# The merge's sigmoid gates projected inside the recurrence stage of a hybrid backbone layer

**Profile.** The page is one execution under the profiler, slowest core; times in us unless marked ns, Lnnn a source line. Parts: engine busy times, 40 slices in busy tenths (PEclk is TensorE's granted clock), DMA queues, the critical chain, the costliest instruction groups (busy, mean ns, idle before and its releaser), DMA issues.

```text
span 4330.7 us, 54690 instructions; the slowest of 8 cores (4294.0 to 4330.7 us)
## 1 busy us (share of the span) xinstructions
PE 3262.7 (75%) x18884; PEld 1551.6 (36%) x18884; DVE 1718.4 (40%) x2572; ACT 1582.3 (37%) x2185; POOL 1057.1 (24%) x982
## 2 busy tenths in 40 slices
PE   4655455416888888689788884699999999998990
PEld 2311122102344444334344443344444444444440
DVE  4456566552366666300233333422222222222124
ACT  5577766751066766433133331111111111111104
POOL 1001111115067776100233331112111111111111
PEclk8766677658999999699889985799999999999995
DMA  9501000005456676354434334699999999999979
GB/s 211 105 0 32 16 16 16 16 10 121 99 114 124 131 128 111 78 111 95 165 127 151 122 114 95 121 165 168 172 169 175 169 168 169 173 170 173 171 116 319
DMA packets 357602, 530.99 MB, mean 123 GB/s; under 512 B 138196, under 2 KB 192470, under 8 KB 352982
## 3 DMA queue, kind: packets, MB, share of 16 engines
q0 software_dynamic: 197120, 328.23, 45.3%
q1 hardware_dynamic: 160216, 199.27, 17.2%
HBM read 643.23 MB, written 120.13 MB: 176 GB/s over the span
## 4 chain that ended last, share of the span: by engine, by line
PE 62%; DMA 11%; DVE 8%; ACT 8%; issue 6%; POOL 2%; SPq 1%; another core or an unknown queue 1%; POOLq 1%; DVEq 0%; ACTq 0%
PE psum L1739 11%; PE psum L1720 10%; PE psum L1725 10%; PE psum L1166 5%; PE psum L419 4%; PE psum L1261 4%; PE psum L877 4%; DMA wm<-w_mod 3%; PE psum L893 3%; PE psum L1272 2%; PE psum L950 2%; DMA rpf<-rpbg 2%; DMA sgn<-sg_s 2%; PE psum L1292 2%; DVE I L560 2%
## 5 line engine op out<-in xcount | busy, mean ns | idle before, releaser
L1739 PE MATMUL psum<-WD,HT 128*128 128x512 bf16 x2048 | 476.5, 388 | 52.5 <-DMA WD<-w_exp_down 46.0
L1720 PE MATMUL psum<-XT,WG 128*128 128x512 bf16 x2048 | 485.3, 380 | 20.9 <-DVE XT L1767 20.8
L1725 PE MATMUL psum<-XT,WU 128*128 128x512 bf16 x2048 | 484.1, 379 | 0.0
L1758 ACT ACTIVATE SG<-psum 128x512 f32<-128x512 f32 x256 | 152.8, 597 | 788.8 <-PE psum L1720 780.2
L1782 DVE TENSOR_TENSOR HT<-psum,SG 128x512 bf16<-128x512 f32 x256 | 177.1, 692 | 659.8 <-PE psum L1725 656.0
L430 PE MATMUL psum<-XCB,wg 128*128 128x512 bf16 (+1 forms) x288 | 137.2, 517 | 290.7 <-ACT XCB L493 150.1
L877 PE MATMUL psum<-xnT,wq 128*128 128x512 bf16 (+1 forms) x1088 | 287.9, 392 | 68.9 <-DMA wq<-w_in 68.9
L419 PE MATMUL psum<-xnT,wl 128*128 128x512 bf16 (+1 forms) x1088 | 255.5, 400 | 83.1 <-ACT XIN L455 62.0
L1739 PEld LDWEIGHTS psum<-WD,HT 128*128 128x128 bf16 x2048 | 198.3, 99 | 278.8 <-issue 74.5
L1725 PEld LDWEIGHTS psum<-XT,WU 128*128 128x128 bf16 x2048 | 200.6, 98 | 242.1 <-issue 0.8
L1720 PEld LDWEIGHTS psum<-XT,WG 128*128 128x128 bf16 x2048 | 196.1, 98 | 252.8 <-issue 25.6
(11 more groups left out here) (195 smaller groups left out, 5325.4 us busy)
## 6 DMA issues: line engine op xcount, KB each, us to landing
WG<-w_exp_gate POOLq DMA_DIRECT2D x32, 2048.0 KB, 43.0
WU<-w_exp_up POOLq DMA_DIRECT2D x32, 2048.0 KB, 58.1
WD<-w_exp_down POOLq DMA_DIRECT2D x32, 2048.0 KB, 48.5
VT<-vall_s SPq DMA_DIRECT2D x128, 129.0 KB, 5.7
xin<-x SPq DMA_DIRECT2D x32, 512.0 KB, 8.2
CS<-cos_t SPq DMA_DIRECT2D x64, 256.0 KB, 2.9
CS<-sin_t SPq DMA_DIRECT2D x64, 256.0 KB, 4.0
sg_s<-SGB SPq DMA_DIRECT2D x16, 1024.0 KB, 6.1
```

Source lines behind the costliest of these rows:

```text
L1720: ins = e.matmul(banks[2 + u % 2][:, :], lhsT=wgv[:, k, fc * 128:(fc + 1) * 128], rhs=xtv[:, k, :], start=(k == 0), stop=(k == 7))
L1725: ins = e.matmul(banks[4 + u % 2][:, :], lhsT=wuv[:, k, fc * 128:(fc + 1) * 128], rhs=xtv[:, k, :], start=(k == 0), stop=(k == 7))
L1739: ins = e.matmul(banks[6 + hf][:, :], lhsT=HTv[:, f, s_ * 128:(s_ + 1) * 128], rhs=wdv[:, f % 8, hf * 512:(hf + 1) * 512], start=(f == 0), ...
L1758: e.activation(out=SG[u % 2], in_=banks[2 + u % 2][:, :], func=AF.Silu).then_inc(a_sg, 1)
```

**Timings so far.**

| | us |
|---|---|
| median of 3 runs | 4377.22 (4347.54 to 4592.45) |
| time of the profiled execution | 4332.24 |
| span of its slowest core | 4330.7 |
| spans of the 8 cores | 4294.0 to 4330.7 |

**Computes.**

```python
D_MODEL, SEQ, CTX_LEN = 1024, 4096, 256
xn = modulate(rms_norm(x), sh1, sc1)
yg, xr, q, k, v, gr, gn = split_in(xn @ w_in[l] + b_in[l])   # seven slices of 1024 columns
...
for d in range(2):                                           # RG-LRU, both directions
    r = sigmoid(blockdiag(xr, wa) + ba); i = sigmoid(blockdiag(xr, wi) + bi)
    a = exp(-LRU_C * r * softplus(-lam)); b = sqrt(1 - a * a) * (i * xr)
    h = a * h + b                                            # scan over 256 + 4096 tokens
y_rnn = h_lat * gelu(yg)
y_na = neighbourhood_attention(q4, k4, v4, kc4, vc4, na_rpb[l])
mix = sigmoid(gr) * (y_rnn @ w_proj_rnn[l]) + sigmoid(gn) * (y_na @ w_proj_na[l])
x = x + g1 * (mix @ w_out[l])
# then the router, the expert-choice mixture of experts and the final norm
```

**Patch.** The gates' stage is gone. Its 128 tiles are projected in the recurrence, in PSUM banks 4 to 7, with the 16 groups of weight columns loaded two per channel group by GpSimd's queue. TensorE makes three tiles after the first input projection; in the gate calls (., 0, 0) and (., 0, 1) it makes one after every second small tile, in the calls (., 1, 1) and (., 1, 0) four after the last small tile, always three tiles ahead of ScalarE, which evicts one after small tiles 2, 4, 6 and 8 of every call. Each evicted tile is stored by SyncE from a ring of three buffers (128 stores of 128 KB for 16 of 1 MB). To make room, the recurrence's product is written over GY rather than into YB, and its store moves from SyncE's queue to GpSimd's. The three projection weights and the modulation rows are loaded in the last head pair of the attention, over xnT, which is no longer read then; the product of Wo with the modulation moves to the first four slots of the projection stage.

```diff
@@ -337,7 +338,9 @@
         XCB = mem.sb("XCB", TE, BF16)
         GY = [mem.sb("GY%d" % i, NLAT, BF16) for i in range(2)]
         XIN = mem.sb("XIN", TE, BF16)
-        YB = mem.sb("YB", NLAT, BF16)
+        wgc = [mem.sb("wgc%d" % i, 8 * 128, BF16) for i in range(2)]
+        NSG = 3
+        SGT = [mem.sb("SGT%d" % i, 512, BF16) for i in range(NSG)]
         cwv = cw.rearrange("p (j k) -> p j k", k=4)
         lbv = lb.rearrange("p (d a j) -> p d a j", d=2, a=2)
         cnv = cneg.rearrange("p (d j) -> p d j", d=2)
@@ -354,6 +357,10 @@
         d_ix, d_ir, d_sc = sem("d_ixc"), sem("d_iroot"), sem("d_scan")
         q_h, d_yb = sem("q_hsum"), sem("d_yrnn")
         s_yr = sem("yr_out")
+        s_wgc = ring("wgc_in", 2)
+        s_sg = ring("sg_out", NSG)
+        p_gt, a_gt = sem("p_gate"), sem("a_gate")
+        NFB = 4
         LT = {}
 
         def lru_tiles(j):
@@ -380,11 +387,12 @@
         def sp_lru(e, w):
             for (dst, src) in ((cw, convw_d), (cb, convb_d), (lb, lrub_d), (lam, lam_d), (binl, binpp_d)):
                 e.dma_start(out=dst, in_=src).then_inc(s_lc, 16)
-            for j in range(8):
-                w.wait_ge(d_yb, j + 1)
-                e.dma_start(out=yrT_d[:, :, j, :].rearrange("t p c -> p t c"),
-                            in_=YB.rearrange("p (t c) -> p t c", t=8)).then_inc(s_yr, 16)
-            w.wait_ge(s_yr, 128)
+            for n in range(128):
+                u, t = divmod(n, 8)
+                w.wait_ge(a_gt, n + 1)
+                e.dma_start(out=sg_d[u // 8, t, :, u % 8, :], in_=SGT[n % NSG]).then_inc(s_sg[n % NSG], 16)
+            for i in range(NSG):
+                w.wait_ge(s_sg[i], 16 * ((127 - i) // NSG + 1))
 
         def pool_lru(e, w):
             def load(j):
@@ -400,12 +408,25 @@
                     for a_ in range(2):
                         e.dma_start(out=w4v[:, d_ * 2 + a_, :], in_=lruw_d[d_, a_, j]).then_inc(s_wg4[j % 2], 16)
 
+            def load_wgc(u):
+                w.wait_ge(p_gt, 8 * (u - 1))
+                e.dma_start(out=wgc[u % 2].rearrange("p (k n) -> p k n", k=8),
+                            in_=win_v[:, :, 5 * D + u * 128:5 * D + (u + 1) * 128]).then_inc(s_wgc[u % 2], 16)
+
             load(0)
+            load_wgc(0)
+            load_wgc(1)
             for j in range(8):
                 if j < 7:
                     load(j + 1)
+                    load_wgc(2 * j + 2)
+                    load_wgc(2 * j + 3)
                 w.wait_ge(d_sc, 2 * (j + 1))
                 e.tensor_tensor(out=IB[1][:, NCTX:TE], in0=IB[0][:, NCTX:TE], in1=IB[1][:, NCTX:TE], op=ALU.add).then_inc(q_h, 1)
+                w.wait_ge(d_yb, j + 1)
+                e.dma_start(out=yrT_d[:, :, j, :].rearrange("t p c -> p t c"),
+                            in_=GY[j % 2].rearrange("p (t c) -> p t c", t=8)).then_inc(s_yr, 16)
+            w.wait_ge(s_yr, 128)
 
         def pe_lru(e, w):
             def in_proj(j):
@@ -420,7 +441,26 @@
                                            start=(k == 0), stop=(k == 7))
                         ins.then_inc(p_lt, 1)
 
+            def merge_gate(n):
+                u, t = divmod(n, 8)
+                wv = wgc[u % 2].rearrange("p (k n) -> p k n", k=8)
+                t0, t1 = LTILES[t]
+                w.wait_ge(s_wgc[u % 2], 16 * (u // 2 + 1))
+                w.wait_ge(a_gt, n - NFB + 1)
+                for k in range(8):
+                    ins = e.matmul(banks[4 + n % NFB][:, :], lhsT=wv[:, k, :], rhs=xnTv[:, k, t0:t1], start=(k == 0), stop=(k == 7))
+                ins.then_inc(p_gt, 1)
+
+            done = [0]
+
+            def merge_gates(n):
+
+                while done[0] < min(n, 128):
+                    merge_gate(done[0])
+                    done[0] += 1
+
             def gates(j, d_, a_):
+                call = 4 * j + (3 if (d_, a_) == (1, 0) else d_ + a_)
                 w4v = wg4[j % 2].rearrange("p (g m) -> p g m", g=4)
                 w.wait_ge(s_wg4[j % 2], 64 * (j // 2 + 1))
                 w.wait_ge(a_xcb, j + 1)
@@ -429,8 +469,12 @@
                     w.wait_ge(a_lt, g - 3)
                     e.matmul(banks[g % 4][:, 0:t1 - t0], lhsT=w4v[:, d_ * 2 + a_, :], rhs=XCB[:, t0:t1],
                              start=True, stop=True).then_inc(p_lt, 1)
+                    if call % 4 < 2 and t % 2:
+                        merge_gates(4 * call + NFB + t // 2)
+                merge_gates(4 * call + NFB + 3)
 
             in_proj(0)
+            merge_gates(NFB - 1)
             for d_, a_ in ((0, 0), (0, 1), (1, 1)):
                 gates(0, d_, a_)
             for j in range(8):
@@ -454,14 +498,21 @@
                     w.wait_ge(p_lt, g + 1)
                     e.activation(out=XIN[:, t0:t1], in_=banks[g % 4][:, 0:t1 - t0], func=AF.Identity,
                                  bias=binl[:, 8 + j:9 + j], scale=1.0).then_inc(a_lt, 1)
-                w.wait_ge(d_yb, j - 1)
+                w.wait_ge(s_yr, 16 * (j - 1))
                 for t, (t0, t1) in enumerate(LTILES):
                     g = LT["g", j, t]
                     w.wait_ge(p_lt, g + 1)
                     e.activation(out=GY[j % 2][:, t0 - NCTX:t1 - NCTX], in_=banks[g % 4][:, 0:t1 - t0],
                                  func=AF.Gelu_apprx_tanh, bias=binl[:, j:j + 1], scale=1.0).then_inc(a_lt, 1)
 
+            def merge_gate(n):
+                w.wait_ge(p_gt, n + 1)
+                w.wait_ge(s_sg[n % NSG], 16 * (n // NSG))
+                e.activation(out=SGT[n % NSG], in_=banks[4 + n % NFB][:, :], func=AF.Sigmoid,
+                             bias=binl[:, 40 + n // 8:41 + n // 8], scale=1.0).then_inc(a_gt, 1)
+
             def gates(j, d_, a_):
+                call = 4 * j + (3 if (d_, a_) == (1, 0) else d_ + a_)
                 if a_ == 0:
                     w.wait_ge(d_ir, 2 * j + d_)
                 elif d_ == 0:
@@ -474,6 +525,8 @@
                     w.wait_ge(p_lt, g + 1)
                     e.activation(out=dst[:, t0:t1], in_=banks[g % 4][:, 0:t1 - t0], func=AF.Sigmoid,
                                  bias=lbv[:, d_, a_, j:j + 1], scale=1.0).then_inc(a_lt, 1)
+                    if t in (2, 4, 6, 8):
+                        merge_gate(4 * call + t // 2 - 1)
 
             def exps(j, d_):
                 w.wait_ge(d_lc, 2)
@@ -569,9 +622,8 @@
                     conv(j + 1)
                 scan(j, 1)
                 w.wait_ge(q_h, j + 1)
-                w.wait_ge(s_yr, 16 * j)
                 w.wait_ge(a_lt, LT["g", j, 7] + 1)
-                e.tensor_tensor(out=YB, in0=IB[1][:, NCTX:TE], in1=GY[j % 2], op=ALU.mult).then_inc(d_yb, 1)
+                e.tensor_tensor(out=GY[j % 2], in0=IB[1][:, NCTX:TE], in1=GY[j % 2], op=ALU.mult).then_inc(d_yb, 1)
 
 
...
         WVv = WV.rearrange("p (k n) -> p k n", k=8)
+
+        mem.off = m_persist
+        affT = mem.sb("affT", 32 * 16)
+        m_aff = mem.off
+        Wr = mem.sb("Wr", 8 * D, BF16)
+        Wn = mem.sb("Wn", 8 * D, BF16)
+        Wo = mem.sb("Wo", 8 * D, BF16)
+        modb3 = mem.sb("modb3", 4096)
+        wrt = mem.sb("wrt", 128)
+        assert mem.off <= m_xnT
+        Wrv = Wr.rearrange("p (k n) -> p k n", k=8)
+        Wnv = Wn.rearrange("p (k n) -> p k n", k=8)
+        Wov = Wo.rearrange("p (k n) -> p k n", k=8)
+        s_w3 = ring("w3_in", 3)
+        s_mb3 = sem("modb3_in")
+        s_wrt = sem("wrt_in")
         s_nc = sem("na_consts_in")
...
@@ -808,6 +876,10 @@
                         load_vc(hp + 1)
                     if u % 8 == 2 and 6 * hp + u // 8 + 7 < 48:
                         load_rpf(6 * hp + u // 8 + 7)
+                    if G == 48 * 7 + 8:
+                        w.wait_ge(p_qk, 136)
+                        e.dma_start(out=modb3, in_=modb_d).then_inc(s_mb3, 16)
+                        e.dma_start(out=wrt, in_=wrt_d).then_inc(s_wrt, 16)
             w.wait_ge(d_yn, 64)
             e.dma_start(out=ynT_d[:, :, 7, :].rearrange("t p c -> p t c"),
                         in_=YN.rearrange("p (t c) -> p t c", t=8)).then_inc(s_yn, 16)
@@ -866,6 +938,9 @@
                     cos(rot_at(G))
                 if rot_done_at(G) is not None:
                     add(rot_done_at(G))
+            w.wait_ge(p_qk, 136)
+            for i, (dstv, src) in enumerate(((Wrv, wpr_d), (Wnv, wpn_d), (Wov, wout_d))):
+                e.dma_start(out=dstv, in_=src.rearrange("(k p) n -> p k n", p=128)).then_inc(s_w3[i], 16)
 
         def pe_na(e, w):
@@ -1112,107 +1187,25 @@
 
 
         mem.off = m_xnT
-        bing = mem.sb("bing", 56)
-        wgc = [mem.sb("wgc%d" % i, 8 * 128, BF16) for i in range(2)]
-        SGB = [mem.sb("SGB%d" % i, NLAT, BF16) for i in range(2)]
-
-        Wr = mem.sb("Wr", 8 * D, BF16)
...
-        def sp_gate(e, w):
-            e.dma_start(out=bing, in_=binpp_d).then_inc(s_bing, 16)
...
-        def pool_gate(e, w):
...
-        def pe_gate(e, w):
...
-        def act_gate(e, w):
...
-        def dve_gate(e, w):
...
@@ -1256,6 +1247,7 @@
```

(57 more changed lines are left out.)

**Predicted.** It took the gates' stage as bound by TensorE and the recurrence as a chain with TensorE busy half the time. With 266 us removed and 137 added, 129 us shorter: 4225 us, between 4160 and 4300.

**Effect.** Run time went down by 2.7%.

The kernel takes 4220.71 us (median of 4 runs, 4219.24 to 4239.4). Its ratio to the kernel before is 0.9727, 95% interval [0.9696, 0.9758]. Two of the four runs before were disturbed (4592.45 and 4641.82 us, far above the others), so this ratio, like every ratio and median time of the experiments, goes by undisturbed runs alone and is not the quotient of the medians.

What follows compares the result with a forecast made beforehand.

Steps and rivals of the forecast that it cites:

- 266 us removed: Gates' stage: its TensorE-bound run from 1818.5 to 2062.8 us, the near-idle time ahead and the last store all go.
- 137 us added in the recurrence: Recurrence: seven cycles grow by 112 us; the first, unhidden calls and the last add 25.
- nothing elsewhere: Attention, projection and experts: predicted change 0; of the weights it said only that they will have landed by then.
- one small term: Recurrence's projection, 24.7 us per cycle: starts with fewer tiles ready, adding 1 to 3 us a cycle.
- The waits at both ends: Gates' stage: TensorE nearly idle from 1800 to 1820 us ahead, last store of about 6 us behind; both go.
- the one for the projection's first blocks: Projection's start: the 32.1 us wait stays, as those loads still stand behind the stage's end.
- 16 us were predicted: Recurrence: growth of each cycle of 95.4 us, which gets 16 more tiles, four of them hidden under the half-sum wait.
- 112 were forecast: Recurrence: growth of seven cycles together, at about 16 us each.
- 25 were forecast: Recurrence outside the seven cycles: the first, unhidden calls and the last add 25 us.
- The step that carried the term: Gate call behind the half-sum: alternating tiles cost 2.6 to 4 us a hand-over, so 13 to 17 us replace 5.
- up to twice that: Merge tile on TensorE in the recurrence: 1.76 us, up to double at the low clock.
- The prediction's way to the other side: Recurrence: low clock and 128 small stores add 30 us or more a cycle, about 4350 us; no chance of its own.

**Where the prediction held, and which of its steps failed.**

The prediction said 4225 us, from three terms: 266 us removed, 137 us added in the recurrence, nothing elsewhere. The kernel took 4220.71 us, a ratio of 0.9727 [0.9696, 0.9758]. The two large terms held within 8 us; the term that was put at nothing failed, one small term had the wrong sign, and the nearness of the sum is in part luck, as told below. In what follows a merge tile is one of the 128 tiles that moved (eight matmuls), a small tile one of the recurrence's own gate tiles (one matmul), and a cycle the time from one half-sum to the next.

**The main cause of the gain: a stage that TensorE alone filled is gone, and its work fits into a stage where TensorE was idle half the time.** From the attention's last store to the projection's first matmul it took 283.9 us before and 20.9 after (by the medians of eight cores), 263.0 us less, with 266 predicted (its own parts, from 1800 to 2062.8 us and a last store of 6, sum to 269). The waits at both ends went with the stage, as forecast, and the one for the projection's first blocks stayed at 32.1 us, as forecast. The same 128 tiles cost 128.9 us in the recurrence. They cost less than they took alone partly because some hide: with the four tiles per group that are made ahead of the half-sum left out, the time did not get shorter (ratio 0.9734 against 0.9727). Without them the granted clock of the stage fell too (0.79 to 0.81, against 0.84 to 0.86), so they may cost a little.

**What the tiles cost where they stand: the place right, the seven cycles 9 us too dear.** The cycle grew from 94.9 to about 110 us; 16 us were predicted, 15 measured. The last cycle, with no next group behind it, grew by only 12. From the first half-sum to the eighth it took 646 us before and 749 after, 103 more, where 112 were forecast; the rest of the recurrence added 26, where 25 were forecast. The step that carried the term is that the gate call behind the half-sum pays, as merge tiles and small tiles pass there in turn through the same two engines. The timeline of one such call after the change (core 1; start us, us, engine, line, operation, count [idle before, releaser]):

```profile
891.82 8.83 POOL L425 TENSOR_TENSOR I<-I,I 128x4096 f32<-128x4096 f32 x1 [28.54 <-DVE I L613]
...
902.53 0.70 ACT L511 ACTIVATE SGT<-psum,binl 128x512 bf16<-128x512 f32 x1
...
903.37 3.57 PE L451 MATMUL psum<-xnT,wgc 128*128 128x512 bf16 x8 [3.37 <-ACT SGT L511]
...
907.47 0.69 ACT L526 ACTIVATE I<-psum,lb 128x512 f32<-128x512 f32 x1 [3.66 <-PE psum L470]
908.06 0.68 ACT L511 ACTIVATE SGT<-psum,binl 128x512 bf16<-128x512 f32 x1
...
908.88 3.57 PE L451 MATMUL psum<-xnT,wgc 128*128 128x512 bf16 x8 [1.08 <-ACT SGT L511]
...
912.82 0.69 ACT L526 ACTIVATE I<-psum,lb 128x512 f32<-128x512 f32 x1 [3.50 <-PE psum L470]
913.41 0.68 ACT L511 ACTIVATE SGT<-psum,binl 128x512 bf16<-128x512 f32 x1
...
914.24 1.89 PE L451 MATMUL psum<-xnT,wgc 128*128 128x512 bf16 x8 [1.29 <-ACT SGT L511]
...
916.33 0.48 ACT L526 ACTIVATE I<-psum,lb 128x256 f32<-128x256 f32 x1 [1.66 <-PE psum L470]
916.70 0.68 ACT L511 ACTIVATE SGT<-psum,binl 128x512 bf16<-128x512 f32 x1
```

ScalarE evicts a merge tile, TensorE may then make the next one (3.57 us), only behind it stands the next small tile, and ScalarE waits 3.66 us for that; then 3.50 and 1.66 us for the next two. From one merge eviction to the next it takes 5.5, 5.4 and 3.3 us, and two small tiles are evicted in each; before, two of them took 1.1 us (18 in 10.08 us). The call lasts from 900.8 to 917.3 us, 16.5 us (13 to 17 were forecast); before, two such calls together took 10.08 us:

```profile
420.39 10.08 ACT L475 ACTIVATE I<-psum,lb 128x512 f32<-128x512 f32 x18 [12.23 <-POOL I L408]
```

Two interventions bear out the place. With those four merge tiles left out and more store buffers the cycle fell to 99.0 to 100.1 us: that one call carries about 10 of the 15 us, the eight tiles of the two other calls on the chain about 4 to 5. With the same work, but TensorE's four merge tiles of that call after its small tiles, the cycle fell to 107.6 to 109.6 us and the ratio to 0.9663. So the alternation alone is some 2 us of those 10. How the other 8 divide between TensorE's matmuls, the evictions and the hand-overs is not shown: with one matmul a tile and more store buffers the cycle fell by some 5 us, but TensorE's clock fell too (0.68 against 0.85), so that is no clean price of the matmuls.

**The clock's part.** Two of the three tiles above took 3.57 us, one 1.89. The busy times of that moment (us, engines, then the granted clock, third figure from the end) tell the levels:

```profile
893.00:900.00 7.00, 4.84 (x22) 1.91 (x21) 0.00 (x0) 2.88 (x5) 7.00 (x1) 1.00 0.12 40
900.00:910.00 10.00, 5.55 (x14) 1.78 (x14) 4.43 (x1) 4.85 (x8) 4.91 (x8) 0.61 0.33 100
910.00:917.00 7.00, 5.64 (x21) 2.07 (x19) 0.03 (x1) 2.52 (x5) 1.47 (x3) 0.83 1.48 169
```

It was 1.00 up to 900 us and 0.61 from 900 to 910, where TensorE stood idle for 3.37 us while the half-sum ended, then 0.83; at 0.5 it is 1.2 GHz, at 1.0 it is 2.4. The prediction took a tile as 1.76 us "up to twice that", 3.52, and that is about what both levels gave. The Trainium skill, page "TensorE: Matmul & The Clock Gate", section "What's actually happening", gives the same two levels; the trace agrees, with 3.57 against 1.89 us for the same eight matmuls.

**A step with the wrong sign: the recurrence's projection.** The prediction added 1 to 3 us a cycle, because it would start with fewer tiles ready. Its 104 matmuls on the chain did not get longer: six such runs took 24.2 us in the mean before (23.07 to 24.69) and 23.7 after (23.24 to 24.53), on the slowest core of each. The granted clock within such a run was 0.88 before (445.7 to 470.5 us) and 0.93 after (489.7 to 513.3 us), with TensorE busy 68 us of 100 in the stretch around it in place of 51.

**The step that failed: the early weight loads hold up the attention, and the prediction had put the attention at nothing.** It said only that the weights would have landed in time. They did, but the attention's seventh result store, issued right behind those loads, took 20.7 us to land in place of at most 9.3 before (core 0), and VectorE, which has a single buffer for the result, waited 13.0 us for it. The attention grew by 14.3 us. With the loads held back until that store had landed, the wait was gone and the stretch from that store to the last one shrank from 66.0 to 55.6 us; with the loads put behind the attention altogether, the attention took 807.0 us against 817.5, and 803.2 before. So some 10 of the 14.3 us are this wait, and what the other 4 are stays open. The Trainium skill, page "DMA: Bandwidth & Descriptors", section "Issuing engines are not separate DMA queues", says that transfers from any engine run on the same 16 DMA engines and interleave; the trace agrees: the store came from SyncE, the loads from GpSimd. Still the early loads pay: with them put back behind the stage's end the ratio was 0.9814, some 38 us worse.

**The starting point, and the luck.** The three terms sum to -129 us, measured -115.5 on the median core: the gain was forecast 13.5 us too large. The recurrence, 8 us cheaper than forecast, stands against 3 us less removed, 14.3 in the attention and 4.5 in the experts; the last was not looked into. The time itself was counted from about 4354 us (4225 + 129), without a reason, and not from the stated median of 4377.22; the measured ratio and time put the kernel before at 4339 (4220.71 / 0.9727). A start 15 us too high and a gain 13.5 us too large cancel, and so 4225 came within 5 us of 4220.71: that nearness is luck. Taken from the stated median the same 4225 us would be a ratio of 0.965, too large a gain.

**The ring of three buffers: a rival that was wrong here, but near.** The prediction's way to the other side let the small stores hold ScalarE. With all the work there, five buffers brought nothing (ratio 0.9727; cycle 109.3 to 109.6 us on the four cores whose granted clock stayed at 0.85). But with TensorE's tiles cut to one matmul, or those behind the half-sum left out, ScalarE did wait for that ring, and two more buffers took 3 us and 5 us off the cycle.

**What to carry to other kernels.**

Filling an engine's idle time in a stage that is a chain of other engines pays when the filled stage would otherwise stand alone, but its price is not its work: ask of each place in the chain whether the added tile stands ahead of a wait (here nearly free) or behind it (paid: here about 10 us for four tiles, some 2 of them for the order alone). When a removal experiment brings less than its theory says, look in its trace for the next limit before dropping the theory; here a ring of three store buffers hid up to 5 us a cycle. Look at the clock too: leaving out TensorE's work slowed the matmuls that stayed. When loads are moved to run under other work, list the stores of that work which have a single buffer, and issue the loads behind them.

**What the runs showed of the hardware.**

A store of 128 KB that lands in 1.9 us in the median took 8.9 us when a 1 MB store and seven loads were issued from another engine within some 6 us of it (one matmul a merge tile, core 7; the longest of that core took 9.9); a 1 MB store that lands in 5.5 us in the median took 20.7 us when issued right behind three weight loads of 2 MB each in SBUF (core 0 after the change). Making a stage's TensorE busier raised its granted clock from 0.69 to 0.83 (400 to 500 us), and matmuls that had nothing to do with the change got slightly shorter (24.2 to 23.7 us in the mean for 104 of them). Taking seven of eight matmuls out of the added tiles brought the clock of the stage back from 0.86 to 0.67 (330 to 990 us, core 0), and one-matmul tiles of the same work got longer, from 436 ns to 562 in the mean (core 0, five store buffers, 320 to 900 us).
